# A layer's end as matmuls by diagonal matrices: the sum of x and two expert rows in PSUM, norms that read PSUM, and the next layer's splits between them

### Which function is being tuned?

```python
for l in range(DEPTH):                       # DEPTH = 2
    proj = einsum('btd,de->bte', x, w_in[l])
    ya, yb, yc = three token mixers on slices of proj
    y_mix = concatenate([ya, yb, yc]) @ w_out[l]
    x = layernorm(ALPHA * x + y_mix, ln1_g[l], ln1_b[l])
    x = layernorm(ALPHA * x + moe(x), ln2_g[l], ln2_b[l])
# moe: softmax router, top 2 of the experts of one group; 16 experts of width 512;
# y = gate_1 * expert_1(x) + gate_2 * expert_2(x) for every token
```

### What does the change do?

TensorE computes ALPHA*x + g1*row1 + g2*row2 as three float32 matmuls per half tile with diagonal stationary matrices, accumulated in PSUM banks 4 to 7, two pairs in turn. ScalarE makes the diagonals: that of x once, those of the gates for every tile, into two buffers. VectorE's statistics and its centring read PSUM. The next layer's transposes and splits run between the norms, one tile behind, in banks 0 to 3. Tile 3's rows land in a buffer of their own. Several semaphores are merged, and the count of PSUM turns runs on over the layers.

```diff
+XT_PAIRS = 2
...
+        rows3 = sb("rows3", [P, 2, D_MODEL])
...
-                  Xe[:, 0], Xe[:, 1], yb[:, 0], yb[:, 1]]
+                  rows3[:, 0], rows3[:, 1], yb[:, 0], yb[:, 1]]
+        diag_w = act_g.rearrange("p (b j c) -> p b j c", b=2, j=2)
+        diag_x = act_h[:, 0:P]
...
+                def turn_tile(i):
+
+                    t, r = TAIL_ORDER[i], rows_of(TAIL_ORDER[i])
+                    b = take(i % XT_PAIRS, 1)
+                    if t < 4 and after < 0:
                         pe.wait_ge(x_loaded[t], 16)
+                    elif after >= 0:
+                        pe.wait_ge(s["x_tile_ready"], after * TILES + i + 1)
                     pe.sem_inc(s["waits_apart"], 1)
                     for k in range(KC):
...
+                done = pe.value_load(passes_i[0:1, l + 1:l + 2], min_val=1, max_val=DEPTH * PASSES)
+                pe.wait_ge(s["diag_x"], l + 1)
+
+                def combine(i):
+
+                    t, r = TAIL_ORDER[i], rows_of(TAIL_ORDER[i])
+                    b = take(2 + i % 2, 1)
+                    wait_apart(pe, got[t], pe.snap(done * 32))
+                    pe.wait_ge(s["diag_ready"], l * TILES + i + 1)
+                    for h in range(2):
+                        cols = slice(h * 512, h * 512 + 512)
+                        terms = ((diag_x, x[:, t]), (diag_w[:, i % 2, 0], landed[2 * t]), (diag_w[:, i % 2, 1], landed[2 * t + 1]))
+                        for n, (d, v) in enumerate(terms):
+                            op = nc.tensor.matmul(ps[0:r, b + h, :], d[0:r, 0:r], v[0:r, cols], start=n == 0, stop=n == 2)
+                    op.then_inc(s["z_ps"], 1)
+
+                for i in range(TILES):
+                    combine(i)
+                    if l + 1 < DEPTH and i:
+                        turn_tile(i - 1)
+                if l + 1 < DEPTH:
+                    turn_tile(TILES - 1)
...
+            def x_high(l, i):
+
+                t, r, b = TAIL_ORDER[i], rows_of(TAIL_ORDER[i]), 2 * (i % XT_PAIRS)
+                act.wait_ge(s["xT_ps"], l * TILES + i + 1)
+                src = ps[:, b:b + 2, :].rearrange("p b (k c) -> p (b k) c", c=P)[:, :, 0:r]
+                nc.scalar.activation(xsT[:, 0, :, t * P:t * P + r], src, ACT.Copy).then_inc(s["xT_high"], 1)
...
+                def diagonals(i):
+
+                    if i > 1:
+                        act.wait_ge(s["z_ps"], l * TILES + i - 1)
+                    t, r = TAIL_ORDER[i], rows_of(TAIL_ORDER[i])
+                    for j in range(2):
+                        op = nc.scalar.activation(diag_w[0:r, i % 2, j, 0:r], ident[0:r, 0:r], ACT.Copy, scale=weight[0:r, t, j:j + 1])
+                    op.then_inc(s["diag_ready"], 1)
+
+                act.sem_inc(s["got_scaled"], TILES)
+                nc.scalar.activation(diag_x, ident, ACT.Copy, scale=keep_x[:, 0:1]).then_inc(s["diag_x"], 1)
+                diagonals(0)
+                diagonals(1)
                 for i, t in enumerate(TAIL_ORDER):
-                    scale_first(t, done)
                     root(TILES + i, t)
+                    if 0 < i < TILES - 1:
+                        diagonals(i + 1)
+                    if l + 1 < DEPTH and i:
+                        x_high(l + 1, i - 1)
+                if l + 1 < DEPTH:
+                    x_high(l + 1, TILES - 1)
...
+            def x_low(l, i):
+
+                t, r, b = TAIL_ORDER[i], rows_of(TAIL_ORDER[i]), 2 * (i % XT_PAIRS)
+                dve.wait_ge(s["xT_high"], l * TILES + i + 1)
+                src = ps[:, b:b + 2, :].rearrange("p b (k c) -> p (b k) c", c=P)[:, :, 0:r]
+                TT(xsT[:, 1, :, t * P:t * P + r], src, xsT[:, 0, :, t * P:t * P + r].bitcast(f32), ALU.subtract)
+                dve.drain()
+                dve.sem_inc(s["xT_low"], 1)
+                free(dve, i % XT_PAIRS, 1)
...
-                    add_rows(t, i, done)
+                    b = 4 + 2 * (i % 2)
+                    dve.wait_ge(s["z_ps"], l * TILES + i + 1)
                     for h in range(2):
-                        V.bn_stats(stats[0:r, t, 6 * h:6 * h + 6], x[0:r, t, h * 512:(h + 1) * 512])
+                        V.bn_stats(stats[0:r, t, 6 * h:6 * h + 6], ps[0:r, b + h, :])
                     dve.drain()
                     V.bn_aggr(mv[0:r, t, :], stats[0:r, t, 0:12])
                     dve.drain()
                     dve.sem_inc(s["mv_ready"], 1)
-                    centre(t, lngb2)
-                    dve.drain()
+                    STT(x[0:r, t, :], ps[0:r, b:b + 2, :].rearrange("p b c -> p (b c)"), mv[0:r, t, 0:1], lngb2[0:r, 0, :],
+                        ALU.subtract, ALU.mult)
+                    dve.drain()
+                    free(dve, 2 + i % 2, 1)
                     dve.wait_ge(s["std_ready"], l * 2 * TILES + TILES + i + 1)
                     V.reciprocal(lnrs[0:r, t, 0:1], lnrs[0:r, t, 0:1])
                     dve.drain()
                     finish(t, lngb2, "x_tile_ready")
+                    if l + 1 < DEPTH and i:
+                        x_low(l + 1, i - 1)
+                if l + 1 < DEPTH:
+                    x_low(l + 1, TILES - 1)
```

More of the change, by code:

```diff
@@ L38 @@
 PASS_UNITS = PAIRS * PAIR_UNITS
-PAIR_TURNS = (21, 19, 22, 22)
+XT_PAIRS = 2
 FIRST_UNITS = SPLIT_SLOTS
@@ L206, in build_program @@
         lngb2 = sb("lngb2", [P, 2, D_MODEL])
-        sb("gap2", [P, 2632])
+        rows3 = sb("rows3", [P, 2, D_MODEL])
+        sb("gap2", [P, 584])
         raw_b = sb("raw_b", [P, 3, UNIT])
@@ L286, in build_program @@
         ps = ctx.enter_context(nc.psum_tensor("ps", [P, 8, 512], f32))
-        SEMS = """waits_apart conv_loaded ident_loaded tables_loaded params_loaded zeroed params_ready small_in small_exp prob_exp lg_shifted x_tile_ready
+        SEMS = """waits_apart conv_loaded ident_loaded tables_loaded params_loaded zeroed params_ready exp_in exp_done x_tile_ready
           passes_known m_high m_low m_used w_high v_split e_used
@@ L293, in build_program @@
           k_sig q_silu v_b g_b k_ready clamped log_ab arg_ready e_ready qk_ready lev_ps lev_done
-          eb_ready p_ready tr_ps kT_sb ks_sb vx_ready kv_ps s_new ds_ps s_ready o_ps sq_sb ms_ps ms_root y_b y_a
+          eb_ready p_ready tr_ps kT_sb vx_ready kv_ps s_new ds_ps s_ready o_ps sq_sb ms_ps ms_root y_b y_a
           hg_out hg_in
-          rot_swapped rot_sin rot_k rot_q v_c g_c sc_ps sc_ready qd_ready cks_ps ctr_ps ckT_sb cks_sb cvx_ready ckv_ps cs_new
+          rot_swapped rot_sin rot_k rot_q v_c g_c sc_ps sc_ready cks_ps ctr_ps ckT_sb cks_sb cvx_ready ckv_ps cs_new
           cds_ps cs_ready co_ps co_sb cmean_ps cd_ready csq_sb cvar_ps cvar_root y_c cs_out cs_in
           y_high y_low mv_ready std_ready  ln_loaded w_out_ps ln1_done x1T_ps x1T_sb
-          lg_ps mask_ready pos_ps routed first_high first_low
+          routing_ps mask_ready routed first_high first_low
           blanked rows_out xt_ps xe_high xe_low silu_done h_done ht_ps ht_high ht_low
-          ye_sb out_rows got_scaled combined out_done
+          ye_sb out_rows got_scaled diag_x diag_ready z_ps combined out_done
           states_turned hg_sout""".split()
@@ L592, in _ @@
             pe.wait_ge(s["ident_loaded"], 32)
+            taken = [0, 0, 0, 0]
             for l in range(DEPTH):
@@ L596, in _ @@
                 pairs = pe.snap(before * PAIRS)
-                uses = [0, 0, 0, 0]
                 unit = [0]
@@ L602, in take @@
                     for i in range(first, first + pairs):
-                        pe.wait_ge(pair_free[i], l * PAIR_TURNS[i] + uses[i] + 1)
-                        uses[i] += 1
+                        pe.wait_ge(pair_free[i], taken[i] + 1)
+                        taken[i] += 1
                     return 2 * first
[L608 to L613, removed]
+                def turn_tile(i):
+                    t, r = TAIL_ORDER[i], rows_of(TAIL_ORDER[i])
+                    b = take(i % XT_PAIRS, 1)
+                    if t < 4 and after < 0:
                         pe.wait_ge(x_loaded[t], 16)
+                    elif after >= 0:
+                        pe.wait_ge(s["x_tile_ready"], after * TILES + i + 1)
                     pe.sem_inc(s["waits_apart"], 1)
@@ L619, in _ @@
                     op.then_inc(s["xT_ps"], 1)
+                after = -1
+                if l == 0:
+                    for i in range(TILES):
+                        turn_tile(i)
+                after = l
                 def project_half(b, half, token_major):
@@ L731, in _ @@
                 b = take(2, 1)
-                pe.wait_ge(s["ks_sb"], l + 1)
+                pe.wait_ge(s["kT_sb"], l + 1)
                 pe.wait_ge(s["vx_ready"], (l + 1) * 4)
@@ L827, in retained @@
                     pe.wait_ge(s["sc_ready"], l * 2 + j + 1)
-                    pe.wait_ge(s["qd_ready"], l * 2 + j + 1)
                     pe.wait_ge(s["cs_ready"], l * 2 + j + 1)
@@ L988, in _ @@
                 turn_x1(4, take(3, 1))
-                logits(4).then_inc(s["lg_ps"], 1)
```

(42 more changed lines are left out.)

### What did one profiled run look like?

How to read it: one execution, slowest core, us unless ns; L and a number is a source line. 1 busy time by engine, 2 the same in 40 slices (tenths; PEclk the granted TensorE clock), 3 DMA queues, 4 the chain that set the end, 5 groups by cost and what they waited for, 6 DMA issues and landing times.

```text
span 1504.4 us, 23232 instructions
## 1 busy us (share of the span) xinstructions
PE 1263.0 (84%) x8184; PEld 1113.6 (74%) x8184; DVE 1004.0 (67%) x1284; ACT 805.6 (54%) x875; POOL 172.9 (11%) x176
## 2 busy tenths in 40 slices
PE   6999999887199999999169999998853999999960
PEld 6999898787187777777169998988852877777750
DVE  3598534256288888887755984342662888888958
ACT  3544424133078888886326444241323888888851
POOL 5012322000600000000200122210002000000011
PEclk8999989798599999999579999997976999999985
DMA  9535321141679999997502223211416999999933
GB/s 267 194 113 154 102 88 57 60 168 42 216 285 389 388 386 399 387 387 295 183 24 63 74 83 101 88 57 60 168 56 229 375 391 388 392 389 388 400 125 137
DMA packets 124525, 321.52 MB, mean 214 GB/s; under 512 B 12058, under 2 KB 57824, under 8 KB 124320
## 3 DMA queue, kind: packets, MB, share of 16 engines
q1 hardware_dynamic: 102288, 248.02, 44.9%
q10 hardware_dynamic: 11728, 42.11, 7.6%
q0 software_dynamic: 10432, 30.36, 6.0%
HBM read 278.17 MB, written 42.31 MB: 213 GB/s over the span
## 4 chain that ended last, share of the span: by engine, by line
PE 51%; DVE 17%; issue 13%; ACT 9%; DVEq 4%; DMA 3%; ACTq 2%; POOL 1%; POOLq 0%; SPq 0%
PE ps L631 15%; PE ps L1058 9%; PE ps L897 7%; DVE ws L1960 5%; PE ps L1035 5%; PE ps L639 4%; ACT ws L1375 3%; DVE ws_more L1960 2%; PE ps L682 2%; DVEq L2086 1%; PE ps L1017 1%; PE ps L820 1%; DMA xd<-x,di 1%; POOL xd L563 1%; ACT L1446 1%
## 5 line engine op out<-in xcount | busy, mean ns | idle before, releaser
L631 PE MATMUL ps<-xsT,ws 128*128 128x260 f32 x2112 | 272.9, 293 | 7.6 <-DVE ws L1556 4.0
L631 PEld LDWEIGHTS ps<-xsT,ws 128*128 128x128 f32 x2112 | 268.3, 198 | 12.9 <-issue 7.3
L1035 PE MATMUL ps<-ws,XeT 128*128 128x512 f32 x1152 | 276.6, 396 | 0.7 <-DVE XeT L2096 0.7
L1035 PEld LDWEIGHTS ps<-ws,XeT 128*128 128x128 f32 x1152 | 215.7, 190 | 46.7 <-issue 1.1
L1960 DVE TENSOR_TENSOR ws<-raw,ws 128x1024 fp32r<-128x1024 f32 x128 | 152.4, 1221 | 14.6 <-ACT ws L1375 13.4
L1577 DVE TENSOR_TENSOR ws<-raw,ws 128x1024 fp32r<-128x1024 f32 x64 | 89.2, 1431 | 87.9 <-ACT ws L1121 86.4
L897 PE MATMUL ps<-ws,xsT 128*128 128x256 f32 (+1 forms) x960 | 128.6, 299 | 16.2 <-DVE xsT L1888 10.8
L1375 ACT ACTIVATE ws<-raw 128x1024 fp32r<-128x1024 f32 x128 | 129.7, 1056 | 22.2 <-PE ps L1058 15.6
L897 PEld LDWEIGHTS ps<-ws,xsT 128*128 128x128 f32 (+1 forms) x960 | 119.8, 186 | 23.4 <-issue 12.5
L1960 DVE TENSOR_TENSOR ws<-raw_a,ws 128x1024 fp32r<-128x1024 f32 x96 | 112.0, 1220 | 3.2 <-ACT ws L1375 3.1
L1375 ACT ACTIVATE ws<-raw_a 128x1024 fp32r<-128x1024 f32 x96 | 98.7, 1058 | 13.1 <-PE ps L1035 13.1
(11 more groups left out here) (365 smaller groups left out, 1818.5 us busy)
## 6 DMA issues: line engine op xcount, KB each, us to landing
raw<-in_exp_w_up SPq DMA_DIRECT2D x96, 512.0 KB, 8.4
raw<-in_exp_w_gate SPq DMA_DIRECT2D x64, 512.0 KB, 8.3
raw<-in_w_in SPq DMA_DIRECT2D x56, 512.0 KB, 5.7
raw_b<-in_exp_w_gate SPq DMA_DIRECT2D x48, 512.0 KB, 8.6
raw_a<-in_exp_w_down SPq DMA_DIRECT2D x48, 512.0 KB, 5.1
raw_b<-in_exp_w_down SPq DMA_DIRECT2D x48, 512.0 KB, 7.9
raw_a<-in_exp_w_up SPq DMA_DIRECT2D x32, 512.0 KB, 8.4
raw<-in_exp_w_down SPq DMA_DIRECT2D x32, 512.0 KB, 8.4
```

The costliest lines, as they stand in the source:

```text
L631: op = nc.tensor.matmul(ps[:, b + 2 * c + th, 0:HALF], w[a][:, k, c * P:(c + 1) * P], xsT[:, bb, 4 * half + k, th * HALF:(th + 1) * HALF], ...
L1035: op = nc.tensor.matmul(ps[:, 2 * e + m, :], XeT[:, bb, e, 2 * q + kk, :], w[a][:, kk, :], start=q + kk + i3 == 0, stop=q == 3 and kk == 1 ...
```

### How fast was the old version?

| | before |
|---|---|
| median of 3 runs | 1505.76 us (1503.05 to 1508.14) |
| the profiled execution, its own time | 1506.27 us |
| its span in the profile | 1504.4 us |
| busy: PE, DVE, ACT, POOL | 84%, 67%, 54%, 11% |
| mean granted TensorE clock | 0.904 of full |
| chain that ended last, by engine | PE 51%, DVE 17%, issue 13%, ACT 9% |

### What happened to the run time?

Slower: a run takes 1.4% more time than it did.

| | before | after |
|---|---|---|
| median | 1504.40 us (1501.13 to 1508.14, 4 runs) | 1524.07 us (1523.70 to 1531.62, 4 runs) |
| ratio, 95% interval | | 1.0145 [1.0124, 1.0166] |
| the profiled execution, its own time | 1506.27 us | 1523.83 us |
| its span in the profile | 1504.4 us | 1522.0 us |
| busy: PE, DVE | 84%, 67% | 87%, 64% |

The account below looks back on a forecast made before the run. TensorE was taken to become the longer stage at both layer ends, where VectorE bounds before; 5 us more in the last and 3 in the first, less 1 to 2, made about +7 us: 1513 us, range 1503 to 1532.

Parts of the forecast that it names:

- VectorE is relieved of 2.7 us per tile: Both layer ends: VectorE loses two additions per tile, about 1.28 us each, 2.7 us with waits; 4.5 of 7.2 us remain.
- Six float32 matmuls take 5.1 us per tile at full clock and 10.2 at half: TensorE, both layer ends: six matmuls of 512 columns per tile, 0.43 us per record, 5.1 us, or 10.2 at half clock.
- The diagonals' wait makes a period of 8.1 us: Both ends, from tile 2 on: TensorE waits 3 us for statistics, root and diagonals, a period of 8.1 us against 7.2.
- The first two tiles take 13 us together: Start of each layer end: clock at half, back 5.4 us into dense work, so tiles 4 and 0 take 13 us together.
- A full clock at the next projection gives back 1 to 2 us: After the first layer's end: a clock already full for the next projections returns some 1 to 2 of the 3 us lost.
- A wait of about 1 us would give 1497 us: Strongest faster case: diagonals' wait about 1 us and warm projection start, each end 5 us shorter, 1497 us; faster overall 0.14.
- The sum: Both layer ends together: last 5 us more, first 3 us more less 1 to 2 given back, about +7 us, 1513.

### Why was the prediction right in its direction and wrong in its size?

The kernel went from 1504.4 to 1524.1 us where 1513 was forecast from 1505.8, the median known then: slower as forecast, by 20 us and not 7. The chain that was foreseen is there; two terms of the sum were too small, both of them for TensorE's clock.

**The main cause.** The change makes a chain through three engines: a tile's statistics, ScalarE's root, the next tile's diagonals, TensorE's combination. In the last layer each full tile takes 9.7 to 10.0 us by it where VectorE took 7.2 before: TensorE stands still for 2.6 to 2.9 us between tiles, and its granted clock is at half for 3.4 us behind each of these stops. With all diagonals made ahead of the first combination, and all of TensorE's new work kept, the kernel took 1505.4 us: by the medians 18.7 of the 20 us are gone, 12.5 us in the last layer's end and 8.1 in the first one's by their traces. Against the kernel before the change the ratio went from 1.0145 to 1.0021 [1.0005, 1.0036].

- *VectorE is relieved of 2.7 us per tile.* Right. It was busy 978.9 us in place of 1004.0, 2.5 us less for each of the ten tiles, and reading PSUM cost nothing (690 ns against 685 for a statistics instruction).
- *Six float32 matmuls take 5.1 us per tile at full clock and 10.2 at half.* Right: with the diagonals first the period is 5.15 us, and the first tile took 10.3 at half clock. Each matmul is two records, 0.43 us apart. The Trainium skill, page "FP8 and Floating Point Precision", section "TensorE Precision Notes", has true FP32 as four passes through the array; an estimate by it, 4 x 512 columns at 2.4 GHz, is 0.853 us, and the traces agree with 0.86 us from one such matmul to the next.
- *The diagonals' wait makes a period of 8.1 us.* The wait was right (3 us forecast, 2.6 to 2.9 measured), the period was not: 9.73, 9.73 and 10.04 us in the last layer. The first failed step is that the clock would stay full through the stops; its return to half was put at nothing. It fell from 1.00 to 0.50 behind each one (0.53 as the mean of 1486 to 1488 us) and cost 1.7 us every time. With the stops filled by useless matmuls and the waits left in, the periods were 8.03, 8.04 and 8.34 us and that end 4.8 us shorter. The Trainium skill, page "TensorE: Matmul & The Clock Gate", section "HAM oscillation — how this bites in real kernels", tells of bursts of matmuls that each start throttled because of a wait of about 3 to 5 us between them; the trace agrees with 0.53 there, though its stops were 2.6 us. In the first layer, where a transpose fills part of the stop and 1.74 us of it are left, the clock stayed full for two tiles and the period was 8.03 us; behind the first stop, of 2.0 us, it fell, and that period was 9.7. Ahead of that stop stood only the 8-row tile's transposes, 0.66 us, so 2.6 us lay between 128-row work there too.
- *The first two tiles take 13 us together.* 17.1 us in the last layer and 17.2 in the first. This is the second failed step. The clock's return was sized from a dense 128-row projection, and taken from the start of any work. The first tile has 8 rows: through its 10.3 us TensorE was busy and the clock stayed at half, coming back only 3 us into the 128-row tile behind it (6 us in that end of the kernel with the diagonals made first). With the 8-row tile put last, and the diagonals first, it was back 4 us after the first combination's start in the last layer and 6 us in the first, and the kernel took 1499.3 us, 0.24% below the kernel before the change. Part of that gain isn't the clock: 2.4 us of it come from the last tile's short transpose and splits ahead of the next projection. The transfers of the same stretch are not what holds the clock: there it rose while the DMA share was 1.00 (1462 to 1464 us).
- *A full clock at the next projection gives back 1 to 2 us.* It gave back nothing. TensorE idles once more for the last tile's norm and the last split; the projection starts at half clock as before the change.
- *A wait of about 1 us would give 1497 us.* The forecast's own terms don't add up to that: three periods shorter by 2 us in each end take 12 us from 1513, which is 1501. With no wait at all it was 1505.4 us, since the first two tiles cost more than forecast.
- *The sum.* For the last layer's end 5 us were forecast and 14.3 measured: 4.1 of the difference lie in the first two tiles, 5.2 in the three periods. For the first one 3 and 9.2, of which 4.2 in the first two tiles, 1.6 in one period, the rest behind the last norm.

The rivals: TensorE's work as such isn't the loss, as all of it is still in the kernel of 1505.4 us. Nor is the moving of the splits between the norms: alone, with the sum left on VectorE, it gave 1503.6 us, ratio 1.0002 [0.9986, 1.0018], with 1.7 us more in the first layer's end.

What stays open: in the profiled executions the first layer reaches its gather 5.9 us earlier after the change, though its code there is nearly the same, so the two ends lose 23.5 us and the whole only 17.6. A part of it shows in the granted clock (0.83 against 1.00 in the 20 us from 300 on). In the traces of the six kernels with the combination on TensorE the first gather starts at 711.5 to 714.8 us, in those of the two without it at 717.9. So the shift seems to go with the change, but each is one execution, the kernel before spreads over 7 us by itself, and both executions without the combination were longer than their kernels' medians (by 1.9 and 4.2 us). The cause is not shown.

### What carries over to other kernels?

When work is moved from a bound engine to an idle one, look at what releases it per item: operands that depend on nothing in the loop belong ahead of the loop, or the idle engine inherits the loop's latency in place of its own 5 us per item. Even so the move gained nothing here by itself (1505.4 us); only with the order of the tiles changed as well did it come out ahead, by 0.24%. An engine whose clock depends on its recent work is to be costed at the clock that it will have behind its stops, not at the one of a dense stretch elsewhere. Where a tile of few rows and full ones are to be done, measure which of them should stand first.

### What did the runs show of the hardware?

- Matmuls of 8 rows by 8 columns, 512 columns each, did not bring TensorE's clock up, nor hold it: 10.3 us of them back to back ran at 0.50, and with 7.9 us of 128-row matmuls ahead of them, which left the clock at 1.00, it fell to 0.50 some 4.2 to 5.4 us after the last of those (four ends, two kernels), while the engine was busy. From the start of 128-row matmuls at half clock it took 2.8 to 6.2 us until the clock was full. With no work at all it had fallen some 5 us after the last matmul (1454.15 to about 1459 us before the change).
- Behind each of TensorE's stops of 2.62, 2.62 and 2.93 us the granted clock fell to 0.50 within 0.2 to 0.9 us of the start of the next work, and was full again 3.4 us after it fell. Behind the stops of 1.75 and 1.74 us in the first layer, each with 1.04 us of 128-row transposes ahead of it, it stayed at 1.00.
- A diagonal of 128 by 128 costs ScalarE 0.34 us in a pair, and VectorE's statistics and centring run as fast from PSUM as from SBUF (690 and 1284 ns against 685 and 1285).
